# Narrow attention units: both heads turned into one PSUM bank, copied by one engine, values issued behind the next unit's turns

## The chip, the cores and the metric

One core of a Trainium2 chip runs the whole program. The metric is the device time of one execution in microseconds (us), as the median over several executions; lower is better. The core has TensorE (PE; its weight loads are listed as PEld), VectorE (DVE), ScalarE (ACT), GpSimd (POOL) and SyncE (SP), each running its own list of instructions in order; they wait for each other on semaphores only.

## The reference, cut to what matters

Two transformer blocks follow each other on 512 tokens of width 1024, all in 32-bit floats. The first block has an attention with 8 heads of 64 (two key groups): its "selected" part and its "window" part both come down, at this length, to causal attention over all keys so far, each with its own keys and values and each scaled by a gate per row; a compressed part with 31 keys is added. The second block has 4+4 pairs of heads of 64: a "dilated" attention with a table of biases by distance, and a "forgetting" attention with a bias from cumulated gates. For a block of 128 queries each of these computes:

```
s = q @ k.T + bias            # 128 x w, w = 128, 256, 384 or 512 (causal: only keys so far)
p = exp(s - max(s)) / sum     # in the first block times the gate
o = p @ v                     # 64 columns a head
```

The output projections, the gated feed-forward layers and a mixture of experts behind them are not touched.

## The kernel before, in words

**Units.** Each attention is cut into 32 units. A unit is 128 queries against its causal keys for two heads (a = 0, 1). In the first attention (`nsa_pe`, `nsa_act`, `nsa_dve`, `nsa_pool`, units in `NSA`) a group is 8 units of one pair of heads, of widths 128, 128, 256, 256, 384, 384, 512, 512 columns (each query block once for each of the two key sets). In the second (`two_pe`, `two_act`, `two_dve`, `two_pool`, units in `TWO`) a group is 4 units of widths 128, 256, 384, 512. "Narrow" means a width of 128 or 256: 16 units of 32 in each attention.

**The steps of a unit u**, with the line of the profile for the first / second attention:
- *scores* (PE, L1464 / L1883; in the last four groups of the second attention a causal mask is added by L1887): one product a head into bank 2*(u%2)+a of PSUM;
- *maxima* (DVE, L1594 / L1992): adds the bias or mask and takes the row extremum, a head at a time;
- *exps* (ACT, L1560 / L1959): exponentials of both heads from PSUM into SBUF, with their sums;
- *normed* (DVE, L1599 / L1997): a reciprocal; then the rows are scaled (L1647 / L1858), both heads by POOL in a narrow unit, head 0 by DVE and head 1 by POOL in a wide one;
- *turned* (PE, L1472 / L1894): 128x128 transposes of the scaled rows, head 0 into bank 4, head 1 into bank 5;
- *copies*: ACT copies head 0 from bank 4 (L1584 / L1974), DVE copies head 1 from bank 5 (L1634 / L2017) into SBUF;
- *values* (PE, L1495 / L1909): products of values and transposed rows into bank 6 or 7.

**Order.** The order of each engine's list is written out by hand. PE, in iteration u: scores(u+2), values(u-1), any extra turns of the step, turned(u). ACT: exps(u+1), extra steps, copy(u). DVE: normed(u), maxima(u+2), extra steps, copy(u). POOL: the scaling of unit u. Extra steps: at units 9, 17, 25 of the first attention ACT takes a finished output (`y_high`, L1548) and DVE takes it one unit later (`y_low`, L1552); at 11, 13, 19, 21 PE turns a tile of another branch (`turn_ret`, L1513) ahead of turned(u), with the same two takes behind it; PE adds the compressed part (`cmp_values`, L1479) at the first values of groups 1 to 3; in the first group DVE normalises the compressed part (L1620 to L1625) at unit 2 and POOL scales it (L1659) after units 2 and 4. ACT and DVE split a chunk of output weights (L146, L149) at units 14 and 22; in the second attention ACT does so at unit 23 and DVE at unit 24 (`SUMS_AT` + 1 and + 2), between maxima and copy. In the second attention ACT also takes and squares a finished output at units 5, 9, 13, ... (L1929, L1941), DVE takes it at units 6, 10, 14, ... (L1934).

Of the kernel before, what the change touches and what calls it, by code (L numbers as in the profile page):

```python
# [14 lines left out]
P = 128  # L15
# [45 lines left out]
def program(nc, a, out):  # L61
# [5 lines left out]
    with ctx:  # L67
# [1377 lines left out]
        a_t = Sig("attn_PT_mm", 2 * NU)  # L1445
        a_pa = Sig("attn_PT_head0", NU)
        a_pb = Sig("attn_PT_head1", NU)
        a_o = Sig("attn_out_mm", 4)
# [4 lines left out]
        def width(u):  # L1453
            return (NSA[u][1] + 1) * P

        def nsa_pe(pe):
# [11 lines left out]
            def turned(u):  # L1468
                for a in range(2):
                    pe.wait_ge(*normed_at(u, a))  # L1470
                    for b in range(width(u) // P):
                        t = nc.tensor.transpose(PB[:, 4 + a, b * P:(b + 1) * P], PRn[u % 2][:, a, b * P:(b + 1) * P], ident[:])  # L1472
                    t.then_inc(a_t.sem, 1)
# [80 lines left out]
        def nsa_act(act):  # L1554
# [10 lines left out]
            for u in range(NU):  # L1565
# [14 lines left out]
                if u in SPLIT_AT:  # L1580
                    split_to(act, "act", d_od.n0 + SPLIT_AT[u])
                act.wait_ge(*a_t.at(2 * u + 1))
                w = width(u)
                nc.scalar.activation(PTn[u % 2][:, 0, 0:w], PB[:, 4, 0:w], ACT.Copy).then_inc(a_pa.sem, 1)  # L1584
            act.wait_ge(*a_o.at(4))
            y_high(act, 3, 7)

        def nsa_dve(dve):
# [25 lines left out]
            for u in range(NU):  # L1614
# [211 lines left out]
        t_tr = Sig("attn_PT_mm", 2 * NU2)  # L1826
        t_pa = Sig("attn_PT_head0", NU2)
        t_pb = Sig("attn_PT_head1", NU2)
        t_out = Sig("attn_out_mm", 8)
# [17 lines left out]
        def width2(u):  # L1847
            return (TWO[u][2] + 1) * P
# [21 lines left out]
        DIL_SUMS, FOX_SUMS = PB[:, 0, 508:512], PB[:, 6, 0:4]  # L1870

        def two_pe(pe):
            def scores(u):
# [16 lines left out]
            def turned(u):  # L1890
                for a in range(2):
                    pe.wait_ge(*normed2_at(u, a))
                    for b in range(width2(u) // P):
                        t = nc.tensor.transpose(PB[:, 4 + a, b * P:(b + 1) * P], PR2[:, u % 2, a, b * P:(b + 1) * P], ident[:])  # L1894
                    t.then_inc(t_tr.sem, 1)

            def values(u):
                f, c, i = TWO[u]
                n = 4 * f + c
                if i == 0 and n >= 2:  # L1900
                    pe.wait_ge(*t_yl.at(n - 1))
                    pe.wait_ge(*t_sq.at(n - 1))
                pe.wait_ge(*t_pa.at(u + 1))
                pe.wait_ge(*t_pb.at(u + 1))
                v0 = (VA_, VF_)[f] + c * P
# [13 lines left out]
            for u in range(NU2):  # L1919
                if u + 2 < NU2:  # L1920
                    scores(u + 2)
                if u >= 1:
                    values(u - 1)
                turned(u)
            values(NU2 - 1)

# [25 lines left out]
        def two_act(act):  # L1952
# [11 lines left out]
            for u in range(NU2):  # L1964
# [5 lines left out]
                if u == SUMS_AT + 1:  # L1970
                    split_to(act, "act", d_2.n0 + 3)
                act.wait_ge(*t_tr.at(2 * u + 1))
                w = width2(u)
                nc.scalar.activation(PT2[u % 2][0][:, 0:w // P, :].rearrange("p k n -> p (k n)"), PB[:, 4, 0:w], ACT.Copy  # L1974
                                     ).then_inc(t_pa.sem, 1)
# [5 lines left out]
        def two_dve(dve):  # L1981
# [23 lines left out]
            for u in range(NU2):  # L2005
# [10 lines left out]
                w = width2(u)  # L2016
                nc.vector.tensor_copy(PT2[u % 2][1][:, 0:w // P, :].rearrange("p k n -> p (k n)"), PB[:, 5, 0:w]).then_inc(t_pb.sem, 1)  # L2017
            y2_low(dve, KT - 1)
# [851 lines left out]
```

## Time and profile before

| | us |
|---|---|
| median of 3 runs | 1869.71 (1867.91 to 1870.28) |
| the profiled execution, its own time | 1870.54 |
| its span | 1868.4 |
| PE busy | 1761.1 (94%) |
| DVE busy | 759.1 (41%) |
| ACT busy | 554.8 (30%) |
| POOL busy | 237.9 (13%) |
| first attention, from the start of scores(2) to the output projection | 720.15 to 811.19 |
| second attention, from the start of scores(0) to its output projection | 1384.90 to 1466.99 |

The span is the time from the first to the last instruction of the profiled execution; its own time also holds what lies around it. The two attentions are 91 and 82 us of it. A busy PE counts the time that matmuls are in flight, and they overlap, so a short wait of PE shows as the difference of the starts of two groups, and in square brackets behind the later one.

### The profile page before, as it was taken

How to read it: one execution, taken by the hardware profiler on the slowest of the kernel's cores; microseconds unless marked ns; L12 is line 12 of the kernel's file. 1: busy time of each engine (PE TensorE's matmuls, PEld its weight loads, DVE VectorE, ACT ScalarE, POOL GpSimd, SP SyncE). 2: the span in 40 equal slices, each digit the busy share in tenths (PEclk: the TensorE clock that was granted, in tenths of full speed). 3: DMA queues.
4: the chain of work that ended last, by engine and by line, in shares of the span. 5: the costliest groups of instructions: out<-in, count | busy, mean ns of one | idle time of the engine just before them, and what ended most of it. 6: DMA issues, size and time to landing. Idle time of an engine off the chain costs nothing. (4 is left out here: it accounts for less than half of the span.)

```text
span 1868.4 us, 21875 instructions
## 1 busy us (share of the span) xinstructions
PE 1761.1 (94%) x9057; PEld 1301.8 (70%) x9057; DVE 759.1 (41%) x1211; ACT 554.8 (30%) x853; POOL 237.9 (13%) x283
## 2 busy tenths in 40 slices
PE   7998999999999999898999999999999978999993
PEld 6778888888878786577888888878766763333331
DVE  5445232233365345735322232263257462333334
ACT  5235322232342124626222222252247310000001
POOL 3000000000002003310000000010014303333322
PEclk9999999999999998999999999999999978999997
DMA  7223333322232218211433323233320166999974
GB/s 236 91 68 86 94 90 99 103 90 91 91 118 92 85 51 247 80 46 47 112 94 108 90 90 105 98 113 91 91 90 24 54 268 255 362 397 395 378 318 148
DMA packets 179490, 260.93 MB, mean 140 GB/s; under 512 B 18888, under 2 KB 134792, under 8 KB 167120
## 3 DMA queue, kind: packets, MB, share of 16 engines
q1 hardware_dynamic: 155824, 204.66, 32.6%
q0 software_dynamic: 19552, 25.75, 4.4%
q10 hardware_dynamic: 4032, 29.36, 4.0%
q8 instruction: 60, 0.98, 0.2%
q14 instruction: 22, 0.18, 0.0%
HBM read 297.50 MB, written 29.40 MB: 175 GB/s over the span
## 5 line engine op out<-in xcount | busy, mean ns | idle before, releaser
L149 DVE TENSOR_TENSOR RING_R<-RING,RING_R 128x2048 fp32r<-128x2048 f32 (+1 forms) x110 | 250.1, 2276 | 617.2 <-ACT RING_R L146 617.1
L168 PE MATMUL PB<-RING_R,OPS_R 128*128 128x512 f32 (+1 forms) x1056 | 415.3, 393 | 14.1 <-DVE RING_R L149 7.1
L170 PE MATMUL PB<-RING_R,OPS_R 128*128 128x512 f32 (+1 forms) x1056 | 409.3, 388 | 0.0
L169 PE MATMUL PB<-RING_R,OPS_R 128*128 128x512 f32 (+1 forms) x1056 | 409.2, 388 | 0.0
L146 ACT ACTIVATE RING_R<-RING 128x2048 fp32r<-128x2048 f32 (+1 forms) x110 | 208.3, 1897 | 309.9 <-DMA RING<-in_ffn_w_down 137.3
L168 PE MATMUL PB<-OPS_R,RING_R 128*128 128x512 f32 (+1 forms) x768 | 286.3, 373 | 1.2 <-DVE OPS_R L275 1.2
L170 PE MATMUL PB<-OPS_R,RING_R 128*128 128x512 f32 (+1 forms) x768 | 285.9, 372 | 0.0
L169 PE MATMUL PB<-OPS_R,RING_R 128*128 128x512 f32 (+1 forms) x768 | 285.8, 372 | 0.0
L168 PEld LDWEIGHTS PB<-RING_R,OPS_R 128*128 128x128 f32 x1056 | 199.0, 188 | 58.8 <-DVE RING_R L149 9.1
L170 PEld LDWEIGHTS PB<-RING_R,OPS_R 128*128 128x128 f32 x1056 | 199.0, 188 | 40.9
L169 PEld LDWEIGHTS PB<-RING_R,OPS_R 128*128 128x128 f32 x1056 | 199.3, 189 | 38.8 <-issue 0.2
L168 PEld LDWEIGHTS PB<-OPS_R,RING_R 128*128 128x128 f32 x768 | 145.4, 189 | 26.9 <-DVE OPS_R L275 1.6
L169 PEld LDWEIGHTS PB<-OPS_R,RING_R 128*128 128x128 f32 x768 | 145.4, 189 | 24.8
L170 PEld LDWEIGHTS PB<-OPS_R,RING_R 128*128 128x128 f32 x768 | 145.4, 189 | 24.9
L731 ACT ACTIVATE WK<-PB 128x512 f32<-128x512 f32 x44 | 26.4, 599 | 273.0 <-PE PB L170 272.9
L2510 ACT ACTIVATE WK<-PB 128x256 f32<-128x256 f32 x24 | 9.2, 383 | 285.8 <-PE PB L2469 285.8
L2537 DVE TENSOR_TENSOR WK<-PB,WK 128x256 f32<-128x256 f32 x24 | 14.7, 614 | 157.5 <-ACT WK L2510 157.5
L366 ACT ACTIVATE Z<-PB,stat 128x512 f32<-128x512 f32 (+1 forms) x34 | 23.0, 676 | 132.7 <-PE PB L170 132.7
L2685 POOL DMA_DIRECT2D GP<-in_od_cmp_v_w x1 | 1.2, 1171 | 468.7 <-DVE X L542 468.7
L2469 PE MATMUL PB<-RING,WK 128*64 128x512 f32 x256 | 58.6, 612 | 0.0
L2469 PE MATMUL PB<-Z,WK 128*64 128x512 f32 x256 | 56.7, 595 | 0.0
L2469 PE MATMUL PB<-OPS,WK 128*64 128x512 f32 x256 | 56.7, 595 | 0.0
(356 smaller groups left out, 1857.2 us busy)
## 6 DMA issues: line engine op xcount, KB each, us to landing
RING<-in_ffn_w_gate SPq DMA_DIRECT2D x44, 512.0 KB, 4.0
RING<-in_ffn_w_up SPq DMA_DIRECT2D x44, 512.0 KB, 5.3
RING<-in_ffn_w_down SPq DMA_DIRECT2D x44, 512.0 KB, 3.9
RING<-in_w_expert_gate SPq DMA_DIRECT2D x16, 1024.0 KB, 8.2
RING<-in_w_expert_up SPq DMA_DIRECT2D x16, 1024.0 KB, 11.6
OPS<-in_w_expert_gate SPq DMA_DIRECT2D x16, 1024.0 KB, 11.6
OPS<-in_w_expert_up SPq DMA_DIRECT2D x16, 1024.0 KB, 13.7
Y<-in_w_expert_down ACTq DMA_DIRECT2D x14, 1024.0 KB, 10.0
```

The costliest lines, as they stand in the source:

```text
L146: nc.scalar.activation(RING_R[:, high], RING[:, raw], ACT.Copy).then_inc(s_whi, 1)
L149: nc.vector.tensor_tensor(RING_R[:, raw], RING[:, raw], RING_R[:, high].bitcast(fp32), ALU.subtract).then_inc(s_wlo, 1)
L168: nc.tensor.matmul(o, x[0], w[0], start=start, stop=False)
L169: nc.tensor.matmul(o, x[0], w[1], start=False, stop=False)
L170: return nc.tensor.matmul(o, x[1], w[0], start=False, stop=stop)
L366: t = nc.scalar.activation(dst, src, func, scale=rstd) if self.norm.deferred else nc.scalar.activation(dst, src, func)
L731: nc.scalar.activation(SIL[:, k, :], PB[:, BANK[k], :], ACT.Silu).then_inc(self.sl.sem, 1)
L2469: t = nc.tensor.matmul(PB[h, 2 + s % 2, :], XgT[:, s % 2, k, h], moe_gu[g][:, b, :, k, :], start=(k == 0), stop=(k == KT - 1))
L2510: nc.scalar.activation(Hs[:, s % 2, :], PB[:, 2 + s % 2, 0:DE], ACT.Silu).then_inc(m_si, 1)
L2537: nc.vector.tensor_tensor(Hh[:, s % 2, :].rearrange("q (j p) -> q p j", j=2), f(PB[:, 2 + s % 2, DE:2 * DE]), f(Hs[:, s % 2, :]), ALU.mult ...
L2685: pool.dma_start(cmp_w1[1], w1_v[1]).then_inc(s_w1, 16)
```

## The change

For narrow units: both heads are turned into the two halves of one bank, bank 4 for even and bank 5 for odd units; both are copied by one engine, ACT for even and DVE for odd units (one instruction over both heads in the first attention, two instructions in the second). Where a unit and the one ahead of it are both narrow, PE issues turned(u) before values(u-1). This is so for 3 of 8 units in a group of the first attention and for 1 of 4 in the second (the unit of width 256). Wide units are as they were.

```diff
+        def narrow(w):
+            return w <= 2 * P
+        def turned_in_bank(u, w, a):
+            return PB[:, 4 + u % 2, 2 * P * a:2 * P * a + w] if narrow(w) else PB[:, 4 + a, 0:w]
+        def both_heads(u, w):
+            return PB[:, 4 + u % 2, :].rearrange("p (a n) -> p a n", a=2)[:, :, 0:w]
+        def copied_by(name, widths, u):
+            return sum(not narrow(w) or (v % 2 == 0) == (name == "act") for v, w in enumerate(widths[:u + 1]))
...
             def values(u):
-                pe.wait_ge(*a_pa.at(u + 1))
-                pe.wait_ge(*a_pb.at(u + 1))
+                pe.wait_ge(*a_pa.at(copied_by("act", NSA_W, u)))
+                pe.wait_ge(*a_pb.at(copied_by("dve", NSA_W, u)))
...
             for u in range(NU):
                 if u + 2 < NU:
                     scores(u + 2)
-                if u >= 1:
+                both_narrow = u >= 1 and narrow(width(u)) and narrow(width(u - 1))
+                if u >= 1 and not both_narrow:
                     values(u - 1)
...
                 turned(u)
+                if both_narrow:
+                    values(u - 1)
...
         def nsa_act(act):
-                act.wait_ge(*a_t.at(2 * u + 1))
-                nc.scalar.activation(PTn[u % 2][:, 0, 0:w], PB[:, 4, 0:w], ACT.Copy).then_inc(a_pa.sem, 1)
+                if not narrow(w):
+                    act.wait_ge(*a_t.at(2 * u + 1))
+                    nc.scalar.activation(PTn[u % 2][:, 0, 0:w], turned_in_bank(u, w, 0), ACT.Copy).then_inc(a_pa.sem, 1)
+                elif u % 2 == 0:
+                    act.wait_ge(*a_t.at(2 * u + 2))
+                    nc.scalar.activation(PTn[u % 2][:, :, 0:w], both_heads(u, w), ACT.Copy).then_inc(a_pa.sem, 1)
...
         def nsa_dve(dve):
-                dve.wait_ge(*a_t.at(2 * u + 2))
-                nc.vector.tensor_copy(PTn[u % 2][:, 1, 0:w], PB[:, 5, 0:w]).then_inc(a_pb.sem, 1)
+                if not narrow(w):
+                    dve.wait_ge(*a_t.at(2 * u + 2))
+                    nc.vector.tensor_copy(PTn[u % 2][:, 1, 0:w], turned_in_bank(u, w, 1)).then_inc(a_pb.sem, 1)
+                elif u % 2:
+                    dve.wait_ge(*a_t.at(2 * u + 2))
+                    nc.vector.tensor_copy(PTn[u % 2][:, :, 0:w], both_heads(u, w)).then_inc(a_pb.sem, 1)
...
         def two_act(act):
+                act.wait_ge(*t_tr.at(2 * u + (2 if narrow(w) else 1)))
+                if narrow(w) and u % 2:
+                    continue
+                if narrow(w):
+                    for a in range(2):
+                        t = nc.scalar.activation(PT2[u % 2][a][:, 0:w // P, :].rearrange("p k n -> p (k n)"), turned_in_bank(u, w, a), ACT.Copy)
+                    t.then_inc(t_pa.sem, 1)
+                    continue
...
         def two_dve(dve):
+                w = width2(u)
+                if narrow(w) and u % 2 == 0:
+                    continue
                 dve.wait_ge(*t_tr.at(2 * u + 2))
+                if narrow(w):
+                    for a in range(2):
+                        t = nc.vector.tensor_copy(PT2[u % 2][a][:, 0:w // P, :].rearrange("p k n -> p (k n)"), turned_in_bank(u, w, a))
+                    t.then_inc(t_pb.sem, 1)
+                    continue
```

`two_pe` is changed as `nsa_pe` is (`TWO_W` in the place of `NSA_W`); `turned` of both writes through `turned_in_bank`; the semaphores of the copies are counted for 3 of 4 units each.

## Rows read from the trace of the kernel before

**Rows 1.** Busy times by engine in a stretch: the two attentions, and what follows.
```profile
722.00:812.00 90.00, 80.91 (x638) 48.49 (x639) 64.72 (x211) 55.21 (x166) 37.06 (x52) 0.94 0.43 123
1386.00:1466.00 80.00, 72.86 (x626) 45.07 (x627) 61.84 (x215) 56.32 (x176) 37.13 (x53) 1.00 0.11 38
1467.00:1480.00 13.00, 13.00 (x63) 10.88 (x62) 1.27 (x4) 3.05 (x5) 8.16 (x10) 1.00 0.38 108
```
**Rows 2.** Who waited for whom (total us, times, longest): first attention, then second.
```profile
PE PB L1495 <- DVE Z L1634: 6.7, 16, 0.9
PEld PB L1472 <- POOL Z L1647: 4.1, 14, 0.7
...
PE PB L1909 <- DVE Z L2017: 5.1, 9, 1.0
```
**Rows 3.** Groups of instructions by form: the copies of DVE (busy us, mean ns).
```profile
L1634 DVE COPY Z<-PB 128x512 f32<-128x512 f32 x8 | 5.5, 688 | 6.3 <-PE PB L1472 6.3
L1634 DVE COPY Z<-PB 128x256 f32<-128x256 f32 x8 | 3.4, 421 | 3.2 <-PE PB L1472 3.2
```
**Rows 4.** Timeline, second attention, units 5 to 7: start, length, engine, line.
```profile
1399.85 0.73 DVE L1992 CUSTOM_DVE_ANT_0 PB<-PB,GP 128x512 f32<-128x512 f32 x1
...
1400.14 0.49 PE L1883 MATMUL PB<-WK,Z 64*128 64x128 f32 x4
1400.50 0.42 DVE L2017 COPY Z<-PB 128x256 f32<-128x256 f32 x1
...
1401.07 0.66 PE L1909 MATMUL PB<-Z 128*64 128x128 f32 x8 [0.44 <-DVE Z L2017]
...
1403.73 0.43 DVE L1992 CUSTOM_DVE_ANT_0 PB<-PB,Y 128x256 f32<-128x256 f32 x1
...
1404.07 0.47 DVE L1992 CUSTOM_DVE_ANT_0 PB<-PB,Y 128x256 f32<-128x256 f32 x1
```
**Rows 5.** Timeline, second attention, values of width 256 in groups 5 and 7.
```profile
1438.88 0.42 DVE L2017 COPY Z<-PB 128x256 f32<-128x256 f32 x1
...
1439.89 0.66 PE L1909 MATMUL PB<-Z 128*64 128x128 f32 x8
...
1460.95 0.66 PE L1909 MATMUL PB<-Z 128*64 128x128 f32 x8 [0.92 <-DVE Z L2017]
```
**Rows 6.** Timeline, second attention, unit 24, where DVE splits weights.
```profile
1446.32 2.29 DVE L149 TENSOR_TENSOR RING_R<-RING,RING_R 128x2048 fp32r<-128x2048 f32 x1
...
1448.96 0.44 PE L1909 MATMUL PB<-Z 128*64 128x128 f32 x4 [1.00 <-DVE Z L2017]
1448.98 1.09 POOL L1858 TENSOR_SCALAR ST<-ST,two_den,ones 128x256 f32<-128x256 f32 x2 [2.98 <-DVE two_den L1997]
```
**Rows 7.** Timeline, first attention, group 2 (units 16 to 23), PE and others.
```profile
773.84 0.69 DVE L1552 TENSOR_TENSOR OPS_R<-PB,OPS_R 128x512 fp32r<-128x512 f32 x1
...
774.77 0.16 DVE L1599 RECIPROCAL nsa_scale<-nsa_den 128x2 f32<-128x2 f32 x1
...
775.00 0.66 PE L1495 MATMUL PB<-Z 128*64 128x128 f32 x8 [0.24 <-DVE Z L1634]
775.02 1.09 POOL L1647 TENSOR_SCALAR Z<-Z,nsa_scale,gate_s 128x256 f32<-128x256 f32 x2 [1.60 <-DVE nsa_scale L1599]
...
775.59 0.66 PE L1513 MATMUL PB<-ident,Y 128*128 128x128 f32 x4
...
776.61 1.13 PE L1464 MATMUL PB<-STG,ST 64*128 64x512 f32 x4
```
**Rows 8.** Timeline, first attention, group 3, without the extra turn.
```profile
798.47 1.13 PE L1464 MATMUL PB<-STG,ST 64*128 64x512 f32 x4
```
**Rows 9.** Timeline, first attention, group 0, units 2 and 3.
```profile
729.04 1.05 POOL L1659 TENSOR_TENSOR WK<-WK,cmp_den 128x512 f32<-128x512 f32 x1 [3.06 <-DVE cmp_den L1625]
...
729.44 1.12 PE L1495 MATMUL PB<-Z 128*64 128x128 f32 x8 [0.21 <-DVE Z L1634]
...
731.84 1.78 PE L1464 MATMUL PB<-STG,ST 64*128 64x512 f32 x4
```

More of the change, by code:

```diff
@@ L1445, in program @@
         a_t = Sig("attn_PT_mm", 2 * NU)
-        a_pa = Sig("attn_PT_head0", NU)
-        a_pb = Sig("attn_PT_head1", NU)
+        a_pa = Sig("attn_PT_head0", NU * 3 // 4)
+        a_pb = Sig("attn_PT_head1", NU * 3 // 4)
         a_o = Sig("attn_out_mm", 4)
@@ L1454, in width @@
             return (NSA[u][1] + 1) * P
+        def narrow(w):
[6 more added lines that the diff above has]
+            return sum(not narrow(w) or (v % 2 == 0) == (name == "act") for v, w in enumerate(widths[:u + 1]))
+        NSA_W = [width(u) for u in range(NU)]
         def nsa_pe(pe):
@@ L1470, in turned @@
                     pe.wait_ge(*normed_at(u, a))
+                    o = turned_in_bank(u, width(u), a)
                     for b in range(width(u) // P):
-                        t = nc.tensor.transpose(PB[:, 4 + a, b * P:(b + 1) * P], PRn[u % 2][:, a, b * P:(b + 1) * P], ident[:])
+                        t = nc.tensor.transpose(o[:, b * P:(b + 1) * P], PRn[u % 2][:, a, b * P:(b + 1) * P], ident[:])
                     t.then_inc(a_t.sem, 1)
@@ L1826, in program @@
         t_tr = Sig("attn_PT_mm", 2 * NU2)
-        t_pa = Sig("attn_PT_head0", NU2)
-        t_pb = Sig("attn_PT_head1", NU2)
+        t_pa = Sig("attn_PT_head0", NU2 * 3 // 4)
+        t_pb = Sig("attn_PT_head1", NU2 * 3 // 4)
         t_out = Sig("attn_out_mm", 8)
@@ L1870, in program @@
         DIL_SUMS, FOX_SUMS = PB[:, 0, 508:512], PB[:, 6, 0:4]
+        TWO_W = [width2(u) for u in range(NU2)]
         def two_pe(pe):
@@ L1892, in turned @@
                     pe.wait_ge(*normed2_at(u, a))
+                    o = turned_in_bank(u, width2(u), a)
                     for b in range(width2(u) // P):
-                        t = nc.tensor.transpose(PB[:, 4 + a, b * P:(b + 1) * P], PR2[:, u % 2, a, b * P:(b + 1) * P], ident[:])
+                        t = nc.tensor.transpose(o[:, b * P:(b + 1) * P], PR2[:, u % 2, a, b * P:(b + 1) * P], ident[:])
                     t.then_inc(t_tr.sem, 1)
@@ L1902, in values @@
                     pe.wait_ge(*t_sq.at(n - 1))
-                pe.wait_ge(*t_pa.at(u + 1))
-                pe.wait_ge(*t_pb.at(u + 1))
+                pe.wait_ge(*t_pa.at(copied_by("act", TWO_W, u)))
+                pe.wait_ge(*t_pb.at(copied_by("dve", TWO_W, u)))
                 v0 = (VA_, VF_)[f] + c * P
@@ L1921, in two_pe @@
                     scores(u + 2)
-                if u >= 1:
+                both_narrow = u >= 1 and narrow(width2(u)) and narrow(width2(u - 1))
+                if u >= 1 and not both_narrow:
                     values(u - 1)
                 turned(u)
+                if both_narrow:
+                    values(u - 1)
             values(NU2 - 1)
@@ L1971, in two_act @@
                     split_to(act, "act", d_2.n0 + 3)
-                act.wait_ge(*t_tr.at(2 * u + 1))
                 w = width2(u)
-                nc.scalar.activation(PT2[u % 2][0][:, 0:w // P, :].rearrange("p k n -> p (k n)"), PB[:, 4, 0:w], ACT.Copy
+                act.wait_ge(*t_tr.at(2 * u + (2 if narrow(w) else 1)))
[6 more added lines that the diff above has]
+                    continue
+                nc.scalar.activation(PT2[u % 2][0][:, 0:w // P, :].rearrange("p k n -> p (k n)"), turned_in_bank(u, w, 0), ACT.Copy
                                      ).then_inc(t_pa.sem, 1)
@@ L2014, in two_dve @@
                     split_to(dve, "dve", d_2.n0 + 3)
+                w = width2(u)
+                if narrow(w) and u % 2 == 0:
+                    continue
                 dve.wait_ge(*t_tr.at(2 * u + 2))
-                w = width2(u)
-                nc.vector.tensor_copy(PT2[u % 2][1][:, 0:w // P, :].rearrange("p k n -> p (k n)"), PB[:, 5, 0:w]).then_inc(t_pb.sem, 1)
+                if narrow(w):
[3 more added lines that the diff above has]
+                    continue
+                nc.vector.tensor_copy(PT2[u % 2][1][:, 0:w // P, :].rearrange("p k n -> p (k n)"), turned_in_bank(u, w, 1)).then_inc(t_pb.sem, 1)
             y2_low(dve, KT - 1)
```

## The prediction

> **What bounds the kernel now.** I read the busy times by stretch first. In both attentions PE is the fullest engine, 80.9 of 90 us and 72.9 of 80 us, with DVE next at 72% and 77%; right behind the second one PE is busy all the time [rows 1]. So the two attentions are PE's list with some holes in it, and each microsecond that PE loses or wins there reaches the end of the kernel one to one: nothing later has slack that PE's delay could fall into. Second, the table of waits: the holes come ahead of the values (PE for DVE's copy, 6.7 and 5.1 us) and ahead of the turns (for POOL's scaling, 4.1 us) [rows 2]. Third, the timeline, for what ends each hole. There the reader sees that many of these holes lie in wide units, which the change leaves alone. In narrow units PE loses 0.2 us ahead of values(2) in each group of the first attention and 0.2 to 0.9 us ahead of values(1) in most groups of the second.
>
> The edit can win only where PE waits for a copy that the new order gives more time, and where no other wait stands right behind. Both attentions are therefore walked with the durations of the trace. Times are those of the profiled execution (1870.54 us, 0.83 above the median 1869.71); the sum of differences is added to the median.
>
> **Second attention, values of width 256.** In a group (widths 128, 256, 384, 512; positions 0 to 3) the copy of position 1 goes wholly to DVE. DVE's list there is normed(1), maxima(3), copy(1). Maxima(3) waits for scores(3), whose place on PE does not change. [rows 4] show it: the second head of maxima(7) runs from 1399.85, copy(5) follows it without a gap at 1400.50 and ends at 1400.92, and PE starts values(5) at 1401.07. PE had begun scores(8) at 1400.14; 128-column scores hold it for 0.42, so it stood 0.51 us. The turns were long done: DVE's list is what comes last, and it now holds two copies of width 256 instead of one. Because position 2 is wide, values(1) still stand ahead of turned(2), so the new order gives them nothing. DVE's next instruction of this width starts 0.34 behind the one before (1403.73, 1404.07) [rows 4]; one copy alone takes 0.42 [rows 3]. I take 0.34, since the two copies stand back to back: +0.34 us for each group whose values(1) wait for DVE. ACT's spared copy is worth nothing, as ACT ended before DVE. A copy by DVE of width 256 is the last to end there, and DVE goes on with normed(2), its part of the scaling and maxima(4), all 0.34 later as well, so the later holes of the group stay and pay nothing back.
>
> On the cost of a second copy the Trainium skill (Perfetto Trace Analysis, section Optimizing Scalar/DVE Operations) gives a fixed busy time of about 125 ns an instruction for DVE from PSUM and advises fewer, larger ones; at the slope of [rows 3] (688 less 421 ns over 256 columns) a 256-column copy would then keep DVE for an estimated 0.39 us, and six groups would cost 0.3 us more than by the spacing in the rows. It is an argument against the two separate copies, and too small to change the forecast.
>
> This holds in 6 of 8 groups, whose values(1) wait for DVE now (0.18 to 0.92 us; the second and the last of them stand in [rows 4, 5]). In group 5 PE has the column sums of the first half ahead of scores(24): values(21) start at 1439.89 with no wait [rows 5], while copy(21) had ended at 1439.30 [rows 5]. 0.34 fits into that 0.59: nothing. In group 6 DVE splits weights at unit 24 from 1446.32 to 1448.61, and its copy behind them makes values(24) 1.00 late [rows 6]. This copy goes to ACT, so that hole goes. But turned(25) now comes first, and its rows are scaled by POOL only after DVE's reciprocal, behind the same split: POOL ran 1448.98 to 1450.07, and would start 0.2 earlier, without the copy between. Head 1 is turned at 1449.92, done by 1450.29, then values(24) take 0.37: scores(28) start at 1450.66 where they started at 1450.49. +0.17. The stall of 1.00 becomes a stall for POOL. Sum: 6 x 0.34 + 0.17 = +2.2 us. Elsewhere in a group turned(1) ahead of values(0) costs nothing: DVE no longer has copy(0) between, so POOL's rows are there when scores(3) end. Bounds: 0 (if DVE's copy of head 0 ran beside the wait for something else) and 8 x 0.42 + 0.4 = +3.8.
>
> **First attention, groups 1 and 2.** Positions 0 to 3 are narrow. Up to scores(21) the edit wins: turned(17) find rows scaled at once (DVE skips copy(16), so the reciprocal and POOL come nearly 1 us earlier), turned(18) lose their wait for head 1, 0.29. Then turned(19) stand ahead of values(18). DVE: maxima(20) still wait for scores(20); then the output take from 773.84, and without copy(18) (0.33 of the list) the reciprocal of unit 19 moves from 774.77 to 774.44, POOL from 775.02 to 774.69, ending at 775.78 [rows 7]. PE is through with scores(21) and the extra turn before that and stands about 0.2 for head 0 and 0.2 for head 1. Head 1 is turned at 775.83, done at 776.20; now values(18), which before stood in this very wait (started 775.00), take their 0.59: scores(22) start at 776.79 instead of 776.61 [rows 7]: +0.18 a group. DVE's copy(19) of both heads, 512 columns, 0.69 [rows 3], ends at 776.97, long before scores(22) do; ACT's copies of both heads cost 0.1 to 0.2 where ACT has that room. From unit 20 on all is as before, 0.18 later.
>
> **Group 3** has no extra turn and PE met the same POOL wait before: scores(30) at 798.47 [rows 8]. POOL 0.33 earlier, values(26) 0.59 later: +0.26.
>
> **Group 0** is at half clock (this attention was granted 0.94 on average [rows 1], and its first 13 us 0.5, which is 1.2 of 2.4 GHz: scores of width 512 take 1.78 us at 731.84 [rows 9] and 1.13 later [rows 7]). POOL multiplies the compressed part (1.05 us from 729.04 [rows 9]) ahead of the rows of unit 3, so they can't come earlier than 730.08 to 731.17, whatever DVE saves. Before, values(2) filled this wait (729.44 to 730.5); now they follow turned(3), at 731.84. 1.05 us at half clock, part of the scores behind them then at full clock: +0.7. Bounds for all of the first attention: below, the waits that vanish without a new one, 4 x 0.24 + 3 x 0.29 = -1.8 (all of the narrow waits); above, each group pays for its values in full, 1.05 + 3 x 0.59 = +2.8. I take the walk, +0.7 + 2 x 0.18 + 0.26 = +1.3.
>
> Both: +1.3 + 2.2 = **+3.5 us: 1869.7 + 3.5 = 1873.2**. On the profiled execution's own scale 1874.0.
>
> **Rivals.**
> (B) The waits go and none takes their place. All narrow holes: in the second attention 2.5 us ahead of values(1) and 1.0 at unit 24, in the first 1.8: -5.3, so 1864.4. For it: the table puts 11.8 us on DVE's copies [rows 2]. Against it: copy(5) starts the moment that maxima(7) are done [rows 4], so one more copy must come later. It decides at DVE's list: if copy(1) could end before scores(4) do, 0.5 us earlier than in [rows 4], B holds.
> (C) The half clock of group 0 lasts one step longer. The granted clock rose at the end of scores(6), after a stretch with PE nearly full; the new order leaves PE idle for some 1.4 us where values(2) ran. If it rises only after values(3), turned(4) and scores(7), these take 0.46 (1.12 against 0.66 [rows 7, 9]), about 0.6 and 0.65 us more (1.78 against 1.13): +1.7, so 1874.9. Against it: the total work is the same. The Trainium skill (TensorE: Matmul & The Clock Gate, Part 4) says that transposes don't count as PE-busy in the same way, which would favour C, since the turns then stand alone between two idle stretches; by this rule 1874.9 too. The trace doesn't decide it: the clock stayed full from 735 on with turns over a quarter of PE's matmuls.
> (D) The losses fall into room that I don't see (the second copy overlaps more than 0.34, the groups of the first attention come out even): within 1 us of 1870.
>
> **How the numbers follow.** A measurement of this kernel tells 0.2% (3.7 us) from no change. My forecast of +3.5 lies at that bound; its own range is 1871 to 1876 (less than half of the sum to nearly twice it). Chances: the forecast 0.52, B 0.12, C 0.15, D 0.21. Slower by over 0.2% (above 1873.4): 0.27 of the forecast's 0.52, 0.13 of C: 0.40. Faster (below 1866.0): B less a little: 0.11. The rest, 0.49, is no change. The range of 8 in 10 leaves out B's lower part and the top of C: 1866.5 to 1876.5.
>
> **What would show it.** In the second attention the wait ahead of the values of width 256 (position 1) grows to about 0.8 us, ended by DVE, in groups 0 to 4, and to 1.2 in the last; the hole of 1.00 ahead of values(24) is gone and one for POOL stands ahead of turned(25). In the first, waits for DVE ahead of values(2) are gone and PE waits for POOL ahead of turned(3) in each group; groups 1 and 2 take 22.1 us where they took 21.9. Wrong if the group of the second attention gets shorter than 9.4 us, if turned(1) wait for POOL by more than 0.3 in ordinary groups (then slower than forecast), or if the two attentions together move by less than 1 us.

## The result, and the profile after

The changed kernel takes 1874.79 us as the median of 15 runs (1871.03 to 1879.62), the kernel before 1869.85 in 15 runs beside it (1867.74 to 1873.64): a ratio of 1.0023, with a 95% interval of 1.0015 to 1.003, or +2.8 to +5.6 us. (The medians differ by 4.9 us, the ratio by itself says +4.3.) Slower, by a little more than a measurement can tell from nothing. The forecast was 1873.2.

The profiled execution took 1874.41 us (span 1872.4). Its windows, with the columns of [rows 1]: the same two stretches, and the 13 us in which before only the output projection ran.

```profile
722.00:812.00 90.00, 78.59 (x622) 46.76 (x620) 62.89 (x202) 53.74 (x156) 37.03 (x52) 0.96 0.44 125
1386.00:1466.00 80.00, 71.32 (x606) 43.47 (x606) 59.83 (x213) 55.37 (x174) 34.47 (x51) 0.98 0.11 40
1467.00:1480.00 13.00, 11.40 (x71) 9.67 (x72) 2.96 (x7) 3.79 (x7) 7.37 (x10) 0.87 0.22 74
```

PE gets through 16 and 20 fewer matmuls in the same two stretches, and the second attention, which also began 1.8 us later, is not over at 1467. DVE's list did become shorter in the first (62.89 us against 64.72, 9 instructions fewer). That bought nothing, since who waits for whom is now (total us, times, longest; to set beside [rows 2]):

```profile
PEld PB L1488 <- POOL Z L1674: 12.3, 20, 3.5
PEld PB L1924 <- POOL ST L1885: 7.3, 11, 1.6
PE PB L1511 <- DVE Z L1658: 5.8, 12, 0.9
PE PB L1939 <- DVE Z L2061: 5.3, 6, 1.4
PE PB L1488 <- POOL Z L1674: 3.7, 2, 2.9
```

The weight loads of the turns (L1488) wait 12.3 us for POOL's scaling where it was 4.1; the 3.7 us of their products are two of the same waits, seen on PE, and don't add to it. The waits of the first attention for DVE's copies went from 16 to 12: the four that are gone are those of narrow units. In the second, the values of width 256 alone now wait 5.3 us (L2061 is the narrow copy, L1939 the values).

The timeline of the changed kernel (start, length, engine, line), second attention, units 5 to 7, as in [rows 4]:

```profile
1402.02 0.66 PE L1924 MATMUL PB<-ident,ST 128*128 128x128 f32 x4
...
1402.60 0.44 PE L1939 MATMUL PB<-Z 128*64 128x128 f32 x4
...
1402.75 0.73 DVE L2032 CUSTOM_DVE_ANT_0 PB<-PB,GP 128x512 f32<-128x512 f32 x1
1402.97 0.49 PE L1912 MATMUL PB<-WK,Z 64*128 64x128 f32 x4
...
1403.40 0.75 DVE L2061 COPY Z<-PB 128x256 f32<-128x256 f32 x2
...
1404.30 0.66 PE L1939 MATMUL PB<-Z 128*64 128x128 f32 x8 [0.83 <-DVE Z L2061]
```

The turns of unit 5 start at 1402.02 and no longer behind values(4), and it is of no use: DVE has maxima(7) in hand until 1403.40 and copies only then, now twice. One copy took 0.42 [rows 3], both take 0.75, so values(5) start 0.15 behind the second as they started 0.15 behind the only one, and PE stands 0.83 where it stood 0.44.

The same view for the first attention, group 2, as in [rows 7]:

```profile
776.08 0.68 DVE L1571 TENSOR_TENSOR OPS_R<-PB,OPS_R 128x512 fp32r<-128x512 f32 x1
...
776.91 0.63 PE L1529 MATMUL PB<-ident,Y 128*128 128x128 f32 x4 [0.18 <-DVE OPS_R L1571]
776.93 1.09 POOL L1674 TENSOR_SCALAR Z<-Z,nsa_scale,gate_s 128x256 f32<-128x256 f32 x2 [2.03 <-DVE nsa_scale L1622]
...
777.54 0.97 PE L1488 MATMUL PB<-ident,Z 128*128 128x128 f32 x4
...
778.44 0.66 PE L1511 MATMUL PB<-Z 128*64 128x128 f32 x8
778.55 0.69 DVE L1661 COPY Z<-PB 128x512 f32<-128x512 f32 x1 [0.53 <-PE PB L1488]
...
779.03 1.13 PE L1479 MATMUL PB<-STG,ST 64*128 64x512 f32 x4
```

The turns of unit 19 (777.54) take 0.97 us for four transposes that need 0.66: between the heads PE waits for POOL's second row block, which comes 1.09 after 776.93. Values(18) stand behind them, at 778.44. Scores(22) start 7.76 us after the group's first turn (771.27); before it was 7.59 (776.61 less 769.02).

The reader can follow the whole cost by the length of the groups, from the first turn of one to the first turn of the next (the last one to the output projection):

| us | first attention, groups 0 to 3 | second attention, groups 0 to 7 |
|---|---|---|
| before | 25.78, 21.93, 21.94, 20.23 | 9.80, 9.42, 9.41, 9.57, 9.78, 10.37, 11.13, 9.62 |
| after | 27.16, 22.12, 22.11, 20.49 | 10.93, 9.74, 9.74, 9.90, 10.11, 10.23, 11.26, 11.33 |
| forecast | +0.7, +0.18, +0.18, +0.26 | +0.34 in six, 0 in group 5, +0.17 in group 6 |

Three groups stand out above the forecast: group 0 of the first attention (+1.38), and the first and the last of the second (+1.13 and +1.71). In all three the granted clock was half for a stretch where in the profile of before it was full. The timeline of PE in the first and the last of them:

```profile
727.66 0.92 PE L1479 MATMUL PB<-STG,ST 64*128 64x384 f32 x4
731.48 0.97 PE L1488 MATMUL PB<-ident,Z 128*128 128x128 f32 x4 [2.90 <-POOL Z L1674]
732.38 0.66 PE L1511 MATMUL PB<-Z 128*64 128x128 f32 x8
732.97 1.67 PE L1479 MATMUL PB<-STG,ST 64*128 64x512 f32 x4
734.57 1.12 PE L1511 MATMUL PB<-Z 128*64 128x128 f32 x8
...
737.00 1.13 PE L1479 MATMUL PB<-STG,ST 64*128 64x512 f32 x4
...
1467.72 1.55 PE L1939 MATMUL PB<-Z 128*64 128x128 f32 x12 [0.74 <-DVE Z L2064]
1469.20 1.80 PE L1924 MATMUL PB<-ident,ST 128*128 128x128 f32 x8
```

PE had full clock at 727.66 (scores of width 384 in 0.92), stood 2.90 us for POOL ahead of turned(3), and from 733.5, within scores(6), went at half clock again (scores(6) 1.67, values(3) 1.12, against 1.13 and 0.66), until 736.9. The values of unit 30 and the turns of unit 31 at 1467.72 and 1469.20 show the same, against 0.88 and 1.09 at full clock. Whether this belongs to the change or falls on either kernel is what the last four runs are for.

### The profile page after: what moved, and what is told of

Read it like the earlier page. It is cut to its first block and busy times, and to the rows that moved or that the text cites. A ratio compares the mean times of both kernels' runs of the same rounds, so it can differ in the third digit from the quotient of the medians.

```text
span 1872.4 us, 21859 instructions
## 1 busy us (share of the span) xinstructions
PE 1758.6 (94%) x9057; PEld 1300.1 (69%) x9057; DVE 757.5 (40%) x1203; ACT 553.2 (30%) x845; POOL 238.1 (13%) x283
```

## The experiments

Theory A is the walk of the prediction: +0.33 a group in the second attention from DVE's second copy, +0.2 in groups 1 to 3 of the first and +0.7 in group 0 from POOL's rows, which the turned-ahead order now waits for. C is the half clock of group 0 lasting longer. A third reading was that the order, the bank or the copies alone could be good and the other part bad. Each time stands beside that of the kernel before, measured together with it. Intervals are of 95%. Where it says "a single run" there is no interval, and the groups in the trace are what is read. L numbers in the fences are those of each kernel's own text; the steps are named beside them.

**1. The first attention's part alone** (e1): the second attention as before.

```diff
-        two_pe, two_act, two_dve: narrow units in one bank, copied by turns
+        two_pe, two_act, two_dve: as before
```

> Only the first attention is changed; the second is as before. Theory W (the walk of the prediction: each group loses what the values cost behind a wait for POOL): groups 1 and 2 of the first attention (turned(8) to turned(16), turned(16) to turned(24)) take 22.1 us where before took 21.9, the last one 20.5 where before took 20.2, group 0 some 0.7 to 1.4 more; in all +1.3 to +2 us over before, and the second attention takes 82.1 us as before, with full clock. Rival C (the excess over the forecast is the half clock that the new order brings): group 0 shows a second stretch at half clock again, and the kernel is +3 us or more. Rival B (waits go without a new one): the kernel is 1 to 2 us faster than before.

1873.25 against 1870.52: 1.0016 (1.0006 to 1.0026), +2.7 us. Groups 1 to 3 took 22.13, 22.13, 20.50, as in the changed kernel; group 0 took 25.66, and this time without half clock behind the wait. The profiled execution took 1869.88, 3.4 less than this kernel's median, so group 0 may take longer in others.

**2. The second attention's part alone** (e2).

```diff
-        nsa_pe, nsa_act, nsa_dve: narrow units in one bank, copied by turns
+        nsa_pe, nsa_act, nsa_dve: as before
```

> Only the second attention is changed. Theory W (DVE's second copy of width 256 comes last): each ordinary group takes 0.33 us more (9.75 for 9.42), the wait ahead of values(1) is 0.83 instead of 0.44, group 6 is 0.1 to 0.2 longer; +2.1 us in all at full clock. Rival C: what the changed kernel's second attention lost beyond that (4.6 us in its profile) is half clock at its start and end, brought by the change: then those stretches stand here too, and the kernel is +4 us or more. If they are not here and the kernel is near +2, the stretches fall by chance in single executions. Rival B: faster than before by up to 3 us.

1872.34: 1.0005 (0.9996 to 1.0015), +1.8 us between the medians, by itself within what can be told from nothing. The trace, of an execution of 1868.40, tells more: with full clock throughout, the attention's eight groups took 9.97, 9.75, 9.74, 9.90, 10.10, 10.43, 11.25 and 9.95, together 81.09 against 79.10: **+1.99**, where the forecast said +2.2. (Group 5 took 10.37 in the profile of before and 10.19 in run 1 with the same code; against the 78.91 of run 1 the sum is +2.18.) PE's rows in group 2 are those of the changed kernel, 1.32 from the start of the scores of width 128 to the values of width 256 where it was 0.93 (1401.07 less 1400.14):

```profile
1409.30 0.49 PE L1925 MATMUL PB<-WK,Z 64*128 64x128 f32 x4
1410.62 0.66 PE L1952 MATMUL PB<-Z 128*64 128x128 f32 x8 [0.83 <-DVE Z L2077]
```

The two parts add up, as far as medians with such intervals can say: 2.7 + 1.8 = 4.5 of 4.9.

**3. First attention: bank and copies of the change, order of before** (e3).

```diff
-                both_narrow = u >= 1 and narrow(width(u)) and narrow(width(u - 1))
+                both_narrow = False
```

> Only the copies of the first attention are changed (one bank by turns, both heads by one engine); values stay ahead of the next turns, and the second attention is as before. Theory W: the loss comes from the order alone. With the old order DVE is free earlier, POOL starts 0.33 us earlier for unit 3 of a group, and values(2) stand in the wait for POOL again: groups 1 and 2 take 21.5 us (0.4 less than before), group 3 0.3 less, group 0 the same as before: about -1.1 us for the kernel. Rival (the single-engine copy itself costs, since ACT and DVE no longer copy side by side): groups 1 to 3 take 21.9 us or more and the kernel is not faster than before.

1868.99: 0.9993 (0.998 to 1.0005). The groups took 24.89, 21.88, 21.89, 19.91. I had expected 21.5 for groups 1 and 2, where 0.05 was won; only group 3 improved, by 0.3. The 0.9 of group 0 is not the edit's: the untouched kernel took 24.89 there too in its second profile (e14, below). What held groups 1 and 2 back stands in DVE's rows of this kernel's timeline, group 2 (L1669 its copies, L1630 its reciprocal):

```profile
771.99 0.42 DVE L1669 COPY Z<-PB 128x256 f32<-128x256 f32 x1 [0.75 <-PE PB L1493]
...
772.34 0.15 DVE L1630 RECIPROCAL nsa_scale<-nsa_den 128x2 f32<-128x2 f32 x1
...
776.67 0.69 DVE L1669 COPY Z<-PB 128x512 f32<-128x512 f32 x1 [0.35 <-PE PB L1493]
```

With values first, unit 17 is turned late, DVE stands 0.75 us for it and copies both heads (0.42) before it can do the reciprocal of unit 18; and copy(19), of both heads, holds DVE 0.69 where one head took 0.42 [rows 3]. One engine for both heads pays only where that engine has nothing due.

**4. The order alone, both attentions, bank and copies of before** (e6).

```diff
-            return PB[:, 4 + u % 2, 2 * P * a:2 * P * a + w] if narrow(w) else PB[:, 4 + a, 0:w]
+            return PB[:, 4 + a, 0:w]
...
+                if both_narrow:      # head by head as before, so the banks must be empty first
+                    pe.wait_ge(*a_pa.at(u)), pe.wait_ge(*a_pb.at(u))
                 turned(u)
```

> Only the order is changed, in both attentions: turned(u) ahead of values(u-1) for narrow pairs, with the copies and banks of before; as both units use banks 4 and 5, PE waits for the copies of u-1 ahead of turned(u). Theory W: order without the freed DVE is worse than the full change in the first attention: turned(17) wait for POOL by 0.9 us more, each group loses about 1.4 us, some +5 us for the first attention; in the second attention ordinary groups keep their 9.4 us, because DVE's one copy still ends last, and only group 6 loses 0.3: together about +5.5. Rival (the order is harmless and the copies cost): the first attention takes 91 us as before and the whole is within 1 us of before.

1875.62: 1.0029 (1.0015 to 1.0042), +5.1 us. In the first attention the groups took 25.85, 24.21 (with a stretch of half clock), 23.21 and 21.60, so the order costs 1.3 us a group without the second bank. PE's timeline of this kernel has turned(17) and turned(19) of group 2 waiting for POOL:

```profile
773.35 0.67 PE L1493 MATMUL PB<-ident,Z 128*128 128x128 f32 x2 [0.46 <-POOL Z L1682]
...
779.29 0.88 PE L1493 MATMUL PB<-ident,Z 128*128 128x128 f32 x4 [0.43 <-POOL Z L1682]
```

In the ordinary groups of the second it costs nothing (9.41, 9.42), as expected; group 6 took 0.3 more (11.43). What PE waits for ahead of the turns in the first attention is POOL each time (4.8 us in 7 waits) and not the banks: DVE's copy of one head of unit 16 is over at 772.58 and turned(17) start at 773.35. But DVE does that copy ahead of the reciprocal of unit 17 (772.50), and POOL can begin its rows only at 772.75. The changed kernel takes this copy off DVE; whether the order needs the second bank for itself is not shown.

**5. Second attention: copies of the change, order of before** (e9; a single run, 1871.22 beside 1870.98).

```diff
-                both_narrow = u >= 1 and narrow(width2(u)) and narrow(width2(u - 1))
+                both_narrow = False
```

> Second attention: banks and copies of the change, but the order of before (values(u-1) ahead of turned(u)); first attention as before. Theory W: the loss is the copies' and not the order's: ordinary groups take 9.75 us as with the full change. Group 6, where DVE splits weights at unit 24, takes 11.0 to 11.15 (values(24) no longer wait, turned(25) wait for POOL instead). Rival (the order is what costs): ordinary groups take 9.42.

Groups 1 and 2 took 9.74 and 9.74, with the same wait of 0.83 ahead of the values in PE's timeline of this kernel:

```profile
1410.82 0.66 PE L1952 MATMUL PB<-Z 128*64 128x128 f32 x8 [0.83 <-DVE Z L2077]
```

Group 6 took 11.26, as in the changed kernel, where I had expected 11.0 to 11.15. At full clock the groups are those of run 2 (group 5 within 0.05), so all of the second attention's loss is the copies', none the order's.

**6. One copy of both heads by DVE in the second attention** (e4; a single run, 1868.41 beside 1870.98; the rest as run 2).

```diff
-                    for a in range(2):
-                        t = nc.vector.tensor_copy(PT2[u % 2][a]..., turned_in_bank(u, w, a))
-                    t.then_inc(t_pb.sem, 1)
+                    nc.vector.tensor_copy(Z2[:, 2 * (u % 2):2 * (u % 2) + 2, QF_:QF_ + w], both_heads(u, w)).then_inc(t_pb.sem, 1)
```

> As the second attention of the change, first attention as before, but DVE copies both heads of a width-256 unit with one instruction of 512 columns instead of two of 256. Theory W: the wait ahead of values(1) follows the length of what DVE does there: one copy of 512 takes 0.69 us where the two took 0.75, so the wait is 0.77 instead of 0.83 and an ordinary group takes 9.69 instead of 9.75 us. Rival (the fixed cost of a second instruction is the loss, so one instruction mends it): ordinary groups are back at 9.42 to 9.5 us.

Its timeline, DVE's copy of unit 9 and PE's values behind it:

```profile
1408.82 0.69 DVE L2076 COPY Z<-PB 128x512 f32<-128x512 f32 x1
...
1409.65 0.66 PE L1952 MATMUL PB<-Z 128*64 128x128 f32 x8 [0.77 <-DVE Z L2076]
```

0.69 instead of 0.75, the wait 0.77 instead of 0.83, the groups 9.68 and 9.67 instead of 9.74. The length of DVE's copy reaches PE one to one, and joining the two instructions gives back 0.06 of 0.33: the work of the second head is what costs, not its start.

**7. Both heads of every narrow unit of the second attention copied by ACT** (e5), which takes the finished output (`y2_high`, `square2`) behind the copy.

```diff
-                if u >= 5 and u % 4 == 1:
-                    y2_high(act, u // 4 - 1)
-                    square2(act, u // 4 - 1)
...
-                if narrow(w) and u % 2:
-                    continue
                 if narrow(w):
                     for a in range(2):
                         t = nc.scalar.activation(PT2[u % 2][a]..., turned_in_bank(u, w, a), ACT.Copy)
                     t.then_inc(t_pa.sem, 1)
+                if u >= 5 and u % 4 == 1:
+                    y2_high(act, u // 4 - 1)
+                    square2(act, u // 4 - 1)
```

> Second attention: ACT copies both heads of both narrow units, and in units 5, 9, 13, ... ahead of taking and squaring the finished output; the order is that of the change; first attention as before. Theory W, with the end of the copies moved from DVE to ACT: values(1) no longer wait for DVE (start with scores(4)'s end, 0.45 us earlier), but the output's take and square and the exponentials of width 512 come later on ACT by about 1 us, so values(2) wait for ACT's copy of width 384: ordinary groups come out at 9.4 to 9.75 us, group 0, which has no output to take, at 9.45. Rival (only DVE bounds here): ordinary groups take 9.0 to 9.1 us and the kernel is 2.5 to 3 us faster than before.

1871.29 against 1870.98: 1.0006 (0.9997 to 1.0015). This is rival B made true, and the wait comes back elsewhere. PE's timeline of this kernel, from the scores of unit 8:

```profile
1400.18 0.49 PE L1925 MATMUL PB<-WK,Z 64*128 64x128 f32 x4
1400.63 0.66 PE L1952 MATMUL PB<-Z 128*64 128x128 f32 x8
1401.35 1.00 PE L1937 MATMUL PB<-ident,ST 128*128 128x128 f32 x6
1403.04 0.70 PE L1925 MATMUL PB<-WK,Z 64*128 64x256 f32 x4 [0.69 <-ACT ST L2008]
```

Values(5) follow scores(8) at once; but ACT, held by two copies, has the exponentials of unit 7 out of PSUM only 0.69 us after PE wants to put scores(9) there. Groups 1 and 2 took 9.67 against 9.42. Group 0 took 9.72, where I had expected 9.45, and group 6 12.05 at full clock (before 11.13), which I had not costed. Neither engine has room for a second head of width 256 in the middle of a group.

**8. A version from what these runs showed** (e10): in the first attention ACT copies both heads at positions 0 and 2, positions 1 and 3 are split as before, and only units 1 and 2 of a group are turned ahead of the values, never unit 3; in the second ACT copies both heads of the units of width 128, all else as before.

```diff
+        def nsa_by(u):
+            return ("act" if u % 2 == 0 else "split") if narrow(width(u)) else "split"
+        def nsa_swap(u):
+            return u % 8 in (1, 2)
+        def two_by(u):
+            return ("act" if u % 4 == 0 else "split") if narrow(width2(u)) else "split"
+        def two_swap(u):
+            return False
```

> The parts that the walk calls harmless, together. First attention: units at positions 0 and 2 of a group are turned into one bank and copied whole by ACT; units at positions 1 and 3 are turned and copied as before; the turns stand ahead of the values at positions 1 and 2, not at 3 (where POOL's rows come last). Second attention: the unit of width 128 copied whole by ACT, the one of width 256 as before, old order. Theory W: groups 1 and 2 of the first attention take 21.5 us (before 21.9), group 3 19.9 (20.2), ordinary groups of the second 9.42 as before, group 6 10.9 (11.1): about -1.4 us against before, and some 6 us better than the full change. Rival (turns ahead of values always cost, or ACT's double copies do): groups 1 and 2 at 21.9 or more and no gain on before.

1868.13 against 1870.98: **0.9989 (0.998 to 0.9998)**. It beats the kernel before, and with it the changed one, if by an amount that is small beside what one measurement can tell. Groups 1 to 3 of the first attention took 21.53, 21.52 and 19.91 (0.4 less than before), the second attention 78.61 in all (0.5 less, of which 0.2 is group 5 at 10.19, a length that it also had in profiles of the untouched code, as in run 1; 0.2 is group 6, 10.93 for 11.13, as expected). DVE and POOL in its timeline, units 17 and 18:

```profile
771.35 0.29 DVE L1666 COPY Z<-PB 128x128 f32<-128x128 f32 x1
...
771.56 0.15 DVE L1630 RECIPROCAL nsa_scale<-nsa_den 128x2 f32<-128x2 f32 x1
...
771.81 1.09 POOL L1682 TENSOR_SCALAR Z<-Z,nsa_scale,gate_s 128x256 f32<-128x256 f32 x2 [1.61 <-DVE nsa_scale L1630]
```

DVE copies one head of unit 17 without a wait and is at the reciprocal of unit 18 after 0.21. POOL starts the rows of unit 18 2.41 us after the group's first turn (769.40), in run 3 3.45 us after it (772.59 less 769.14). And turned(19) stay behind values(18), which fill the wait for POOL as before.

**9. The changed kernel again, and its first attention's part again** (e11, e12; a single run each), for the half clock.

```diff
 e11: no edit (the changed kernel)
 e12: no edit (the kernel of run 1)
```

> The changed kernel once more, for where its granted clock falls. Theory W: groups 1 to 3 of the first attention take 22.1, 22.1 and 20.5 us and the ordinary groups of the second 9.75 again, since they hang on the order of work alone; group 0 of the first attention takes 25.7 to 27.2 by where the clock comes back. Chance: the half clock at the start of the second attention (first group 10.9 instead of 9.9 us) and at its end (last group 11.3 instead of 9.95) is not at both places again. Rival C (the change brings these stretches): both are there again.

> The first attention's change alone once more. Theory W: groups 1 to 3 take 22.1, 22.1 and 20.5 us; group 0 takes 25.7 us if the clock comes back as in the first look at this kernel, and 0.8 more than a kernel with the old order at the same length of half clock (24.9 at 10.2 us of it, 25.8 at 13.7 us). Rival C: a second fall of the clock inside group 0, as in the changed kernel's profile, and 27 us.

1877.10 and 1877.07, beside 1870.65. Group 0 took 28.09 and 27.23. In e11 the clock stayed half through scores(6) and into the turns of unit 4; in e12 it had risen by values(2) (0.66 at 735.54) and was half again within scores(6) (1.71). PE's timeline in e11, from turned(3) to turned(4):

```profile
733.49 1.23 PE L1488 MATMUL PB<-ident,Z 128*128 128x128 f32 x4 [1.46 <-POOL Z L1674]
734.65 1.12 PE L1511 MATMUL PB<-Z 128*64 128x128 f32 x8
735.70 2.08 PE L1479 MATMUL PB<-STG,ST 64*128 64x512 f32 x4
737.71 1.12 PE L1511 MATMUL PB<-Z 128*64 128x128 f32 x8
738.76 1.17 PE L1488 MATMUL PB<-ident,Z 128*128 128x128 f32 x6
```

At full clock these take 0.97, 0.66, 1.13, 0.66 and 0.87. In e12 the second attention, whose code is that of before, lost more to half clock (3.7 us against run 1) than the changed one had (2.15 against run 2): group 0 10.50, group 6 12.63, group 7 11.11. In e11 such a stretch stood at the start of the second attention (10.53) and not at its end (9.95), so the two do not come together with the change, as the reading by chance had it.

**10. The changed kernel a third time, and the kernel before, taken together** (e13, e14; a single run each).

```diff
 e13: no edit (the changed kernel)
 e14: no edit (the kernel before)
```

> The changed kernel once more, beside the next one on the same chip. Its first attention's group 0 has been 27.16 and 28.09 us (27.23 and 25.66 with the first attention's part alone), where PE's clock was half in the scores of unit 6, or again half from there, in three profiles of four. If the turns ahead of the values are what makes this likely (rival C), scores(6) take 1.6 us or more again and group 0 takes 27 us or more. If it falls by chance with either code, it is as likely 1.13 us and 25.7. Groups 1 to 3 of it take 22.1, 22.1 and 20.5, and groups 1 and 2 of the second attention 9.74 in either case.

> The kernel before once more, on the same chip and in the same call. C: its scores(6) end the half clock, as in all five profiles with the old order and copies in group 0, turned(4) stand at full clock, group 0 takes 24.8 to 25.8 us. Chance: scores(6) or the turns behind them are at half clock here too for more than the scores, and group 0 takes more than 26.5. Groups 1 to 3 take 21.9, 21.9 and 20.2 and groups 1 and 2 of the second attention 9.42 in either case.

1877.10 and 1870.10, beside 1872.28. Group 0 took 27.92 us in e13, with scores(6) at 2.08 once more, and 24.89 in e14, whose timeline of PE reads, from values(2) to scores(6):

```profile
729.40 0.66 PE L1495 MATMUL PB<-Z 128*64 128x128 f32 x8 [0.21 <-DVE Z L1634]
730.65 0.98 PE L1472 MATMUL PB<-ident,Z 128*128 128x128 f32 x4 [0.59 <-POOL Z L1647]
731.55 1.13 PE L1464 MATMUL PB<-STG,ST 64*128 64x512 f32 x4
```

Here values(2) fill the time in which POOL makes the rows, PE stands 0.59, and scores(6) run at full clock. The second attention of e14, the untouched kernel, took 10.62 in its first group, 12.67 and 11.03 in its last two: those stretches of half clock fall on the kernel before as well.

All profiles, by the order in group 0. In the old order a first stretch of half clock can reach into scores(6) (before, 1.78); the last column says whether it was half behind them.

| values(2) behind turned(3) | group 0, us | PE's wait ahead of turned(3) | half clock behind scores(6) |
|---|---|---|---|
| after | 27.16 | 2.90 | yes |
| e11, e13, e12 | 28.09, 27.92, 27.23 | 1.46, 1.45, 1.46 | yes |
| e1 | 25.66 | 1.46 | no |
| e6 (banks and copies of before) | 25.85 | 1.55 | no (a stretch in group 1) |
| **values(2) ahead of turned(3)** | | | |
| before, e2, e5 | 25.78, 25.74, 25.78 | none | no |
| e4, e9, e14 | 24.84, 24.85, 24.89 | 0.59, 0.58, 0.59 | no |
| e3, e10 (other copies) | 24.89, 25.05 | 2.04, 0.76 | no |

The half clock comes in four of six with the new order and in none of eight with the old one. The length of the wait doesn't sort them: 1.46 us went with either clock, e4 and e9 also stood 1.67 us in one piece ahead of values(2), and e3 stood 2.04 us ahead of turned(3), all with full clock behind. Turned(3) and scores(6) of e3, PE's timeline:

```profile
731.75 0.98 PE L1493 MATMUL PB<-ident,Z 128*128 128x128 f32 x4 [2.04 <-POOL Z L1682]
732.66 1.13 PE L1484 MATMUL PB<-STG,ST 64*128 64x512 f32 x4
```

Nor is the place of the runs ruled out: e1 and e6, the two of the new order without it, ran on one chip, e11 to e13 on two others. On one of these e14 ran too, with the old order and without it.

The means of after, e11, e13, e12, e1 and of before, e2, e5, e4, e9, e14 are 27.21 and 25.31, **+1.90**. Part of this is where the count begins: e4 and e9 needed 9.6 us from the start of scores(2) to the first turn, the other nine 8.7. Counted from scores(2) the means are 35.91 and 34.31, **+1.60**. E11, e12 and e13 took 1877.1, above the medians of their kernels (1874.8, and 1873.3 for that of e12), and e1 1869.9, below its own, so the size of the mean is rough.

Of such stretches at the start of the second attention the like can't be said: with its copies changed four profiles of six have one (after, e9, e11, e13; not e2, e4), with the code of before three of five (e3, e12, e14; not the first profile of before nor e1); e5 and e10, with other copies, and e6, with the order alone, have none. E1 and e3 ran the same code there on the same chip.

## Why the prediction was right, and by how much it was not

The time came out 1.6 us above the forecast, inside the range; the forecast lay just below the bound of 0.2%, the measured time just above it. By its steps:

- **Second attention, +2.2: right.** Measured +1.99 in run 2, where no clock disturbs the sum. +0.34 in each of six groups was +0.33 in five and +0.17 in group 0. Group 5, costed at 0, gave +0.06; group 6, costed at +0.17, gave +0.12. There the forecast exchange of one stall for another can be read word for word: turned(25) wait for POOL, and the wait of 1.00 [rows 6] ahead of values(24) is gone. PE's timeline of the changed kernel:

```profile
1453.46 0.97 PE L1924 MATMUL PB<-ident,ST 128*128 128x128 f32 x4 [1.44 <-POOL ST L1885]
...
1454.37 0.44 PE L1939 MATMUL PB<-Z 128*64 128x128 f32 x4
```

- **The price of a second copy, 0.34 from a spacing: right.** It was 0.33 (0.75 less 0.42). The estimate by the Trainium skill (Perfetto Trace Analysis, section Optimizing Scalar/DVE Operations), 0.39, is 0.06 above the measured. The advice of that section, fewer and larger operations, holds in its direction: one copy took 0.69.
- **First attention, groups 1 to 3, +0.18, +0.18, +0.26: right**: +0.19, +0.17, +0.26. DVE's shorter list did bring POOL's rows forward, and less than the values that no longer fill the wait.
- **Group 0, +0.7: this is the step that failed, by rival C.** The walk itself holds where the clock is the same: e1 at 25.66 against e14, the untouched kernel, at 24.89 is +0.77. In both the granted clock fell to half 0.9 us ahead of scores(2) and rose just behind scores(5), 8.2 us behind the first turn. But C, which I gave 0.15, happened in four of six profiles of this order and in none of eight of the other. It was priced at +1.7; e12 less e1, same code, is +1.57, and e11 and e13 less e1 are +2.4 and +2.3. I argued against it that "the total work is the same". In these profiles the half clock goes with the order; by which of its traits is not shown, and the longer wait alone does not bring it (e1, e3). The Trainium skill (TensorE: Matmul & The Clock Gate, Part 4) says that transposes don't count as PE-busy in the same way, and by it the forecast would have been C's 1874.9, where 1874.79 was measured. But e1 had the same transposes in the same places and no half clock behind them, so the runs don't show that the transposes are the cause.
- **The sum.** +1.60 in group 0 and +0.62 in groups 1 to 3 (from the tables) make +2.2 for the first attention, where run 1 measured +2.7 (+1.1 to +4.9); with +2.0 for the second, +4.2, where +4.9 was measured (+2.8 to +5.6).
- **B and D fell** for the reasons given: in the first attention PE now stands for POOL where values(2) had run, in the second DVE's list with maxima ahead of copy(1) ends last, and when it was relieved (run 7) the wait moved to ACT's exponentials.
- **"What would show it"** held for the places of the waits: 0.83 ahead of values(1), 1.39 in the last group (1.2 was expected), the exchange at unit 24, and 22.1 for groups 1 and 2. The waits for DVE ahead of values(2) are gone too. But "the two attentions together" moved by 6.1 us in the profiled pair (the groups of the table) and not by 3.5: 2.15 of the rest is half clock in the second attention (83.24 against the 81.09 of run 2), which the kernel before may have too. The span grew by 4.0 alone, since 1.9 us were won back behind the second attention (399.5 us against 401.4), in a part that the change doesn't touch and that took from 397.9 to 401.4 us over all profiles.

What stays open: why the clock behind the wait was full in e1 and e6 and half in four others of the same order. The runs show how often, not what decides; to tell the order from the chip, e1 and the kernel before would have to be profiled several times each on one chip.

## What to carry to other kernels

Work that sits ahead of a step whose input is late is not in the way, it is what fills the wait: before a consumer is moved behind the next producer, look up when that producer's own input arrives. An engine that copies both heads pays with all that the second one adds (0.33 us here) wherever its list is the last to end, and having the other engine idle meanwhile earns nothing. And a new order can cost more than the walk says if the clock behind it is granted at half: one profile can't show that, several of each kernel can.

## What the runs showed of the hardware

- With the values behind the next turns, in a part of the program that began at half clock, the clock was half again or still in four profiles of six, at 1.5 to 2.4 us each (27.16 to 28.09 less the 25.66 of e1); with the values ahead in none of eight. Waits of PE of 1.46, 1.55, 1.67 and 2.04 us in one piece were followed by full clock (e1, e6, e4, e3), others of 1.46 and 2.90 by half (e12, after).
- Stretches of half clock that cost 1 to 3 us each come and go between profiles of the same kernel: the second attention of the kernel before took 79.10 us in one and 82.85 in the other, while the whole took 1870.54 and 1870.10. In e13 one of them made group 6 14.17 long, against 11.26.
- Two copies of 128x256 from PSUM that follow each other on DVE took 0.75 us, one of both halves 0.69, one alone 0.42. On ACT the two of 128x128 took 0.45, as the timeline of the changed kernel has them:

```profile
1401.06 0.45 ACT L2011 ACTIVATE Z<-PB 128x128 f32<-128x128 f32 x2 [1.25 <-PE PB L1924]
```
